# Last differential head split by component, third weight tile split during each norm, first latent weights loaded earlier

**Profiler page.** How to read it: one execution, slowest core, us unless ns; L and a number is a source line. 1 busy time by engine, 2 the same in 40 slices (tenths; PEclk the granted TensorE clock), 3 DMA queues, 4 the chain that set the end, 5 groups by cost and what they waited for, 6 DMA issues and landing times.

```text
span 2958.4 us, 35313 instructions
## 1 busy us (share of the span) xinstructions
PE 2756.4 (93%) x13229; PEld 2190.7 (74%) x13229; DVE 1688.1 (57%) x2247; ACT 1332.5 (45%) x1906; POOL 0.2 (0%) x4
## 2 busy tenths in 40 slices
PE   6999999996799989999998899988899999999998
PEld 4777777774677767877876667666677878878787
DVE  7678888887676534444455635554664424434345
ACT  5666676663323234444443435655334323223233
POOL 0000000000000000000000000000000000000000
PEclk9999999997899989999999899999799999999999
DMA  7311111101445400000022210000211111111112
GB/s 256 105 36 50 44 35 50 50 28 56 164 135 168 128 16 10 16 6 9 6 100 98 75 37 22 22 15 15 100 36 50 45 48 48 45 50 41 52 37 87
DMA packets 218307, 176.75 MB, mean 60 GB/s; under 512 B 9610, under 2 KB 203106, under 8 KB 218210
## 3 DMA queue, kind: packets, MB, share of 16 engines
q1 hardware_dynamic: 216688, 171.07, 18.4%
q10 hardware_dynamic: 1522, 4.37, 0.4%
HBM read 158.12 MB, written 17.30 MB: 59 GB/s over the span
## 4 chain that ended last, share of the span: by engine, by line
PE 79%; DVE 8%; ACT 6%; DVEq 2%; DMA 2%; issue 2%; SPq 1%; ACTq 0%
PE PS L510 18%; PE PS L512 18%; PE PS L511 18%; PE PS L1296 4%; PE PS L1999 4%; PE PS L1269 2%; PE PS L1283 2%; PE PS L1273 1%; PE PS L1989 1%; PE PS L2490 1%; PE PS L2503 1%; PE PS L1960 1%; DMA gated<-in_w_ada 1%; PE PS L2514 1%; DMA activations<-in_ada_w 1%
## 5 line engine op out<-in xcount | busy, mean ns | idle before, releaser
L510 PE MATMUL PS<-h_high,w_high 128*128 128x512 f32 x2096 | 842.9, 402 | 47.7 <-DVE w_low L532 18.4
L511 PE MATMUL PS<-h_low,w_high 128*128 128x512 f32 x2096 | 824.6, 393 | 0.0
L512 PE MATMUL PS<-h_high,w_low 128*128 128x512 f32 x2096 | 824.2, 393 | 0.0
L510 PEld LDWEIGHTS PS<-h_high,w_high 128*128 128x128 f32 x2096 | 398.8, 190 | 147.2 <-issue 43.8
L512 PEld LDWEIGHTS PS<-h_high,w_low 128*128 128x128 f32 x2096 | 398.2, 190 | 85.5
L511 PEld LDWEIGHTS PS<-h_low,w_high 128*128 128x128 f32 x2096 | 398.7, 190 | 80.1 <-issue 1.7
L532 DVE TENSOR_TENSOR w_low<-raw_weights,w_high 128x1024 fp32r<-128x1024 f32 (+2 forms) x156 | 179.5, 1153 | 159.1 <-ACT w_high L527 158.2
L527 ACT ACTIVATE w_high<-raw_weights 128x1024 fp32r<-128x1024 f32 (+2 forms) x156 | 155.9, 1000 | 234.5 <-PE PS L512 232.0
L1373 ACT ACTIVATE residual<-PS,rest 128x1024 f32<-128x1024 f32 x128 | 141.5, 1111 | 179.0 <-DVE rest L1503 179.0
L3065 DVE SCALAR_TENSOR_TENSOR gated<-rest,gated 128x1024 f32<-128x1024 f32 x44 | 56.6, 1286 | 253.2 <-ACT gated L3033 253.2
L850 DVE SCALAR_TENSOR_TENSOR residual<-PS,rest,residual 128x512 f32 (+1 forms) x104 | 76.2, 749 | 153.5 <-PE PS L512 149.0
(11 more groups left out here) (359 smaller groups left out, 4165.2 us busy)
## 6 DMA issues: line engine op xcount, KB each, us to landing
raw_weights<-in_w_in SPq DMA_DIRECT2D x59, 512.0 KB, 4.2
raw_weights<-in_w_up SPq DMA_DIRECT2D x44, 512.0 KB, 3.8
gated<-in_w_ada SPq DMA_DIRECT2D x12, 1536.0 KB, 7.1
raw_weights<-in_w_out SPq DMA_DIRECT2D x24, 512.0 KB, 3.7
residual<-x_kept SPq DMA_DIRECT2D x3, 4096.0 KB, 13.9
rest<-in_ada_w SPq DMA_DIRECT2D x16, 576.0 KB, 4.9
activations<-in_ada_w SPq DMA_DIRECT2D x8, 1024.0 KB, 14.1
x_kept<-residual SPq DMA_DIRECT2D x2, 4096.0 KB, 13.2
```

The costliest lines, as they stand in the source:

```text
L510: e.matmul(out_, wh[:, k, :], xh[:, k, cols], start=first, stop=False)
L511: e.matmul(out_, wh[:, k, :], xl[:, k, cols], start=False, stop=False)
L512: return e.matmul(out_, wl[:, k, :], xh[:, k, cols], start=False, stop=last_k)
```

**Timings so far.**

- time, median of 3: 2965.27 us (2963.93 to 2967.96)
- the profiled execution: its own time, its span: 2960.16 us, 2958.4 us
- mean granted TensorE clock: 0.969
- TensorE (PE) busy: 2756.4 us, 93%
- weight load (PEld) busy: 2190.7 us, 74%
- VectorE (DVE) busy: 1688.1 us, 57%
- ScalarE (ACT) busy: 1332.5 us, 45%
- the chain that ended last, by engine: PE 79%, DVE 8%, ACT 6%, DVEq 2%, DMA 2%, issue 2%, SPq 1%

**Reference program.**

```python
def _modulation(c, ada_w, ada_b):
    mod = jax.nn.silu(c) @ ada_w + ada_b
    shift, scale, gate = jnp.split(mod[:, None, :], 3, axis=-1)
...
def _diff_attention(h, positions, w_in, ..., subln_g, w_out, lambda_init):
    ...
    def block(qb):
        sc = jnp.einsum('bqhcd,bkhcd->bhcqk', qb, k, preferred_element_type=f32) * scale
        p = jax.nn.softmax(sc, axis=-1)
        p = p[:, :, 0] - lam * p[:, :, 1]
        return jnp.einsum('bhqk,bkhd->bqhd', p.astype(v.dtype), v)
    o = _from_blocks(lax.map(block, _to_blocks(q)))
    o = _rmsnorm(o, subln_g) * (1.0 - lambda_init)
    o = o.reshape(b, s, DA_WIDTH) * jax.nn.silu(z)
    return o @ w_out
...
def first_block(x, c, positions, ...):
    for i in range(DEPTH):
        shift, scale, gate = _modulation(c, ada_w[i], ada_b[i])
        h = _rmsnorm(x, norm_g[i]) * (1.0 + scale) + shift
        y = _diff_attention(h, ...) if i % N_MIXERS == 0 else _mla(h, ...)
        x = x + gate * y
    return _rmsnorm(x, final_norm_g)
...
def second_block(x, c, positions, ...):
        ...
        h = _rmsnorm_2(x, g_mix[l]) * (1.0 + scale1) + shift1
        proj = h @ w_in[l]
        ...
        x = x + (1.0 + gate1) * y
        h = _rmsnorm_2(x, g_ffn[l]) * (1.0 + scale2) + shift2
        up = _causal_dwconv(h @ w_up[l], conv_w[l], conv_b[l])
        gate, val = jnp.split(up, 2, axis=-1)
        x = x + (1.0 + gate2) * ((jax.nn.silu(gate) * val) @ w_down[l])
    return _rmsnorm_2(x, g_final)
```

**Modification.** Four things are done.

- The last head of differential attention gets its own code. Scores, maximum and exponential are issued for each component by itself, the combination follows a turn later, and after the last turn TensorE does seven of eight steps of the first two output tiles (`early_pe`) before the last gate. The split of the gated heads and of the first two output weight tiles moves into this head too.
- The units of modulation that ride with the output projection shift by one tile; the first is multiplied on VectorE before the last gate, and unit 6 moves to the latent input.
- At the three norms behind which a projection follows directly (`norm1`, `norm3`, `norm4`), the third weight tile is split during the norm, into the slot that the last output tile has left. In the feed-forward the slots change their roles, and its third tile goes to bank 0.
- The first weights of latent attention are loaded and split during the last gate tiles of the latent input, in separate regions, and the order of banks of the first sets changes.

```diff
-    gate_b = view(h_at, NT, HALF)
+    gate_b = view(h_at + NT * S, NT, HALF)
...
-    mix_stage = [view(at, NT, MCH) for at in (sc_at + 2 * S, g_at, g_at + 5 * S)]
+    mix_stage = [view(at, NT, MCH) for at in (sc_at, g_at, g_at + 5 * S)]
...
             if self.units:
-                for sm, v in self.src_ready:
-                    wait(e, sm, v)
+                e.wait_ge(*self.first_unit_free)
                 mix_load(e, 0, MIX_A)
-                e.wait_ge(self.gl, self.bg + self.kt)
-                mix_load(e, 1, MIX_B)
+                for n in range(6):
+                    e.wait_ge(s["ws_low"], self.tile + n + 1)
+                    e.dma_start(self.raw(n % 2), self.w[:, :, (n + 2) * P:(n + 3) * P]).then_inc(self.full[n % 2], 16)
+                    if n == 1:
+                        e.wait_ge(self.gl, self.bg + self.kt)
+                        mix_load(e, 1, MIX_B)
+                    if n >= 2:
+                        e.wait_ge(s["md_acc"], MIX_M + n - 1)
+                        mix_load(e, n, (MIX_A, MIX_B)[n % 2])
+                return
             with e.Fori(0, 3) as it:
                 for j in range(2):
                     e.wait_ge(s["ws_low"], 2 * it + (self.tile + j + 1))
                     e.dma_start(self.raw(j), self.w[:, :, bass.ds(2 * P * it + (2 + j) * P, P)]).then_inc(self.full[j], 16)
-                    if self.units:
...
-            if self.b == 1:
+            if self.b < 2:
                 self.rest_pe(e)
+                self.unit_pe(e, 0)
             elif self.early:
                 self.first_pe(e)
             else:
...
                     self.tile_pe(e, 2 * it + j, j)
-                    self.unit_pe(e, 2 * it + j)
+                    self.unit_pe(e, 2 * it + (j - 1))
             self.tile_pe(e, 6, 0)
-            self.unit_pe(e, 6)
+            self.unit_pe(e, 5)
...
-            if self.b == 0:
-                e.sem_inc(self.ev, 2)
...
-                mix_products(e, 0, MIX_A, 32)
-                with e.Fori(0, 3) as it:
-                    for j in range(2):
-                        self.tile_dve(e, 2 * it + j, j, True)
-                        mix_out(e, 2 * it + j)
-                        mix_products(e, 2 * it + (j + 1), (MIX_B, MIX_A)[j], 16 * it + (32 + 16 * j))
+                self.tile_dve(e, 0, 0, True)
+                with e.Fori(0, 2) as it:
+                    for i in range(2):
+                        self.tile_dve(e, 2 * it + (i + 1), 1 - i, True)
+                        mix_out(e, 2 * it + i)
+                        mix_products(e, 2 * it + (i + 1), (MIX_B, MIX_A)[i], 16 * it + (32 + 16 * i))
+                self.tile_dve(e, 5, 1, True)
+                mix_out(e, 4)
+                mix_products(e, 5, MIX_B, 64)
             else:
...
                 self.high(e, 1, t)
+                if t == 3:
+                    self.third_high(e)
...
             self.low(e, 1, NT - 1)
+            self.third_low(e)
...
+        def part(q, c):
+            return 8 * END + 2 * q + c
+
+        def pe_score(e, q, c):
+
+            if q == 0 and c == 0:
+                e.wait_ge(qkr, END + 1)
+                e.wait_ge(kcp, 2 * END + 2)
+            e.wait_ge(ex, part(q - 1, c) + 1 if q else 8 * END)
+            own = slice(64 * c, 64 * c + 64)
+            for n in range(2):
+                e.matmul(banks(2 * c + n), QHL[c][:, q * P:(q + 1) * P], KHH[c][:, n * HALF:(n + 1) * HALF],
+                         start=True, stop=False)
+            for n in range(2):
+                last = e.matmul(banks(2 * c + n), QHL[c][own, q * P:(q + 1) * P], KL[own, n * HALF:(n + 1) * HALF],
+                                start=False, stop=True)
+            last.then_inc(sc, 1)
+
+        def pe_last_head(e):
+            h, prev = END, END - 1
+            for q in range(8):
+                pe_score(e, q, 0)
+                if q >= 2:
+                    pe_trans(e, h, q - 2)
+                if q == 2:
+                    pe_v(e, h)
+                pe_score(e, q, 1)
+                if q == 0:
+                    pe_trans(e, prev, 7)
+                if q == 1:
+                    pe_pv(e, prev, 3)
+                if q == 2:
+                    pe_sumsq(e, prev, 1)
+                if q in (3, 5):
+                    pe_pv(e, h, (q - 3) // 2)
+                if q == 6:
+                    pe_sumsq(e, h, 0)
+            pe_pv(e, h, 2, False)
+            mod_pe(e, h + 3, PJ)
+            pe_trans(e, h, 6)
+            pe_trans(e, h, 7)
+            mod_pe(e, HEADS + 3, PJ, gate_b[:, 0, :], 4)
+            pe_pv(e, h, 3)
+            early_parts[0].early_pe(e, 0)
+            pe_sumsq(e, h, 1)
+            early_parts[0].early_pe(e, 1)
+
         def tensor(e):
             pe_first(e)
             pe_head(e, 0, None, 1)
             with e.Fori(1, HEADS - 1) as it:
                 pe_head(e, it, it - 1, it + 1)
-            pe_head(e, HEADS - 1, HEADS - 2, None)
-            pe_trans(e, HEADS - 1, 7)
-            mod_pe(e, HEADS + 3, PJ, gate_b[:, 0, :], 4)
-            pe_pv(e, HEADS - 1, 3)
-            pe_sumsq(e, HEADS - 1, 1)
+            pe_last_head(e)
...
+        def act_exp_part(e, q, c):
+            i = 2 * (q % 2) + c
+            e.wait_ge(mx, part(q, c) + 1)
+            e.activation(E1 if c else E0[q % 2], banks(2 * c, 2), ACT.Exp, bias=negmax[:, i:i + 1], scale=SCALE,
+                         accum_out=rowsum[:, i:i + 1]).then_inc(ex, 1)
+
+        def act_last_head(e):
+            h, prev, nxt = END, END - 1, early_parts[0]
+            for q in range(8):
+                act_exp_part(e, q, 0)
+                if q == 2:
+                    act_v(e, h)
+                act_exp_part(e, q, 1)
+                if q > 0:
+                    act_evac(e, h, q - 1)
+                else:
+                    act_evac(e, prev, 7)
+                if q == 1:
+                    act_o(e, prev, 1)
+                if q == 2:
+                    act_rstd(e, prev, 1)
+                if q in (3, 4):
+                    nxt.first_high(e, q - 3)
+                if q == 5:
+                    act_o(e, h, 0)
+                if q == 6:
+                    act_rstd(e, h, 0)
+            for k in range(3):
+                nxt.g_high(e, k)
+            act_evac(e, h, 7)
+            for k in range(3, 7):
+                nxt.g_high(e, k)
+            act_o(e, h, 1)
+            act_rstd(e, h, 1)
...
+        def dve_max_part(e, q, c):
+            i = 2 * (q % 2) + c
+            e.wait_ge(sc, part(q, c) + 1)
+            e.tensor_reduce(negmax[:, i:i + 1], banks(2 * c, 2), AX.X, ALU.max, negate=True)
+            e.drain()
+            e.tensor_scalar(negmax[:, i:i + 1], negmax[:, i:i + 1], SCALE, None, ALU.mult).then_inc(mx, 1)
+
+        def dve_probs_both(e, q):
+
+            i = 2 * (q % 2)
+            e.wait_ge(ex, part(q, 1) + 1)
+            e.reciprocal(rinv[:, 0:2], rowsum[:, i:i + 2])
+            e.drain()
+            e.tensor_tensor(rinv[:, 2:3], rinv[:, 1:2], neg_lam, ALU.mult)
+            e.tensor_scalar(E0[q % 2], E0[q % 2], rinv[:, 0:1], None, ALU.mult)
+            e.drain()
+            e.scalar_tensor_tensor(E0[q % 2], E1, rinv[:, 2:3], E0[q % 2], ALU.mult, ALU.add).then_inc(pr, 1)
+
+        def dve_last_head(e):
+            h, prev, nxt = END, END - 1, early_parts[0]
+            e.sem_inc(nxt.ev, 2)
+            for q in range(8):
+                dve_max_part(e, q, 0)
+                if q:
+                    dve_probs_both(e, q - 1)
+                if q == 2:
+                    dve_v(e, h)
+                dve_max_part(e, q, 1)
+                if q == 7:
+                    dve_gate(e, h, 0)
+                    dve_probs_both(e, 7)
+                if q > 0:
+                    dve_evac(e, h, q - 1)
+                else:
+                    dve_evac(e, prev, 7)
+                if q < 3:
+                    dve_mod(e, h, q)
+                if q == 3:
+                    dve_gate(e, prev, 1)
+                if 3 <= q <= 6:
+                    dve_last_gate(e, q - 2)
+            mod_out(e, h + 3, 24 + 3 * h, column["ada_b1"] + 3 * h, PJ)
+            nxt.first_low(e, 0)
+            dve_evac(e, h, 7)
+            mod_out(e, HEADS + 3, 20, column["ada_b0"] + 20, PJ, 4)
+            for k in range(7):
+                nxt.g_low(e, k)
+                if k == 3:
+                    nxt.first_low(e, 1)
+            mix_products(e, 0, MIX_A, 32)
+            dve_gate(e, h, 1)
...
+                if i == 1:
+                    mix_load(e, 6, unit_at(6))
+                    e.wait_ge(s["md_acc"], MIX_M + 6)
+                    mix_load(e, 7, unit_at(7))
...
+        def parts_of(i):
+            return (split[0], next_split)[i] if i < 2 else split[(i + 1) % 2]
+
+        def bank_of(i):
+
+            return 6 if i == 2 else 2 * (i % 2)
+
         def act_split(e, i):
             arrived = (full[i % 2], fb[i % 2] + 16 * (i // 2) + 16)
```

(110 more changed lines are left out.)

114 lines of the change are left out of this document (57 added, 57 removed).

**Predicted.** Around the last differential head, TensorE was taken to wait on VectorE and ScalarE. The terms, 2 - 21 + 8 - 13 - 5 = -29 us, gave about 2936 us, range 2916 to 2954.

**Outcome.** Faster: a run takes 1.5% less time than it did.

The changed kernel takes 2920.11 us (median of 4, 2918.4 to 2920.59), against 2966.61 us for the kernel before in the same runs: ratio 0.9847, 95% interval 0.9835 to 0.986, so 46.5 us faster. The forecast was 2936 us, 29 to 30 us faster; the time lies in its range.

The account below looks back on a forecast made before the run.

Parts of the forecast that it names:

- The waits behind the norms: After the norms: three of TensorE's 12 waits for low weight parts (22.5 us in all) should go, saving 13 us.
- The first latent weights: At the start of latent attention: loading these weights earlier removes their 5.7 us cost, saving 5 us.
- The head: Last differential head: split by component, the second maximum runs under the first exponential, but VectorE is serialized; 2 us lost.
- The tail: Last weighting to end of second output tile: 52.3 us falls to 31 with early tile work, saving 21 us.
- New waits: VectorE's first modulation unit before the last gate, 4 us; third output tile's split after the short rest, 4 us.
- The feared slower way: Head serialized on VectorE, TensorE at lower clock through early tiles: head 25 us more, new waits 12; 2985 us, slower 0.06.

**Why the prediction was right, and where it was too small.**

The kernel became 46.5 us faster (2966.61 to 2920.11 us, ratio 0.9847, 0.9835 to 0.986); 29 to 30 were forecast. No single part carries the outcome; the largest is that the third weight tile behind each norm is split during the norm. Put alone into the kernel before, it saves 14.5 us (ratio 0.9951, 0.9934 to 0.9967). The next are the early latent weights (without them the changed kernel takes 10.7 us more, 8.0 of them in the pause before the latent scores), the output tiles ahead of the last gate (10.7 us more without them, of which the trace places 6.3 us in the tail) and the last gate's products two turns later (5 to 6 us alone). Differences to the changed kernel are uncertain by some 6 us.

- **The waits behind the norms, forecast at 13 us: right in cause and near in size, but misread.** Three of the 12 listed waits for low weight parts, 22.5 us in all, were to go, and the part alone gave 14.5 us. But only two of the 12 lie behind a norm, 7.5 us (5.65 and 1.81), and the list fell by 7.0 us with the part alone; at the first norm TensorE waited 2.49 us for ScalarE. Nor do the three norms share equally: in the trace the third gives 7.7 us (the wait of 5.65 us is gone, and with it the slower first matmuls behind it, 0.43 us apart, which were not costed), the second 2.1, the first 1.2, since modulation units on VectorE bound TensorE just behind it. That makes 11.0 us in the trace; the 14.5 by time are uncertain by 5. Leaving this part out of the changed kernel cost 25 us, because the change also moves a modulation unit to the head of VectorE's queue there, and a late split then waits behind two memsets and 5.2 us of products (TensorE: 5.96 us).
- **The first latent weights, forecast at 5 us: mechanism right, term too small; 10.7 us by time, 8.0 in the trace.** The forecast took the one wait that the list names, 5.7 us. With the weights late again that wait is back (5.82 us) and the matmuls behind it take 13.8 us instead of 11.2. From the kernel before to the changed one, the whole pause between the last input tile and the first score fell from 23.7 to 13.1 us: the wait of 5.67 us, 2.9 us of the wait in front of the scores (5.05 to 2.15; not the early weights' doing, since with the weights late again it stayed at 1.51), and 1.9 us of the matmuls between, which behind the pause start 0.43 us apart instead of 0.23. In the rows the mean granted clock of that pause is 0.84 before, part of it at the lower level (1.2 GHz) behind idle time, and 1.00 after, the upper level (2.4 GHz) throughout. The Trainium skill (TensorE: Matmul & The Clock Gate, "Wait — 56ns, not 53.3ns?") gives 426.7 and 215.7 ns between matmuls of 512 columns at the two levels, with which the trace's 0.43 us agrees; its 0.23 us (0.227) lies 5% above.
- **The head, forecast at 2 us lost: wrong; 12.7 us gained** (82.2 to 69.5 us from first score to last weighting). The step that failed: only the split by component was costed, and not that the last gate's products move from turns 1 to 4 to turns 3 to 6. VectorE had waited 6.65 us for their load, and TensorE 9.29 us behind it. That move alone shortens the head by 6.5 us. The delayed weighting is worth nothing: with the old order of a turn the head takes 67.1 us. What remains, some 6 us (8.7 with the old order), lies between heads that differ in the split instructions: one component's maximum takes 1.22 us instead of 2.29 for both, so ScalarE's exponential starts earlier, and TensorE's wait for the exponentials falls from 18.8 us (the move alone) to 10.9 (9.0 with the old order). That split was not run alone, so this last step is argued from the traces, not shown.
- **The tail, forecast to save 21 us: 10.4 us** (from the last weighting to the end of the second output tile, 42.6 to 32.2). The new length was forecast well (31 us); the old one was wrong by 9.7 us, because the chain's row taken as the last weighting (749.81) is that of the seventh of eight turns. With the first two tiles behind the gate again, TensorE waits 4.2 us for the gate and the tail grows by 6.3; the rest of the 10.4 is left for the splits made ahead of the gate, which were not run alone (TensorE's wait behind the gate was 6.82 us before, 3.04 with the early splits only). The misread row did not cancel: the head entered the sum only as 2 us lost, not by its length, so 9.7 us were added to the saving that was forecast. With the right row the same working gives about 20 us faster, some 2946 us, still in the stated range; that the forecast came nearer is luck.
- **New waits, forecast at 8 us: about 5.** The third output tile waits 2.44 us for its split, runs slower behind that wait, and the six tiles take 5.4 us more. The other one, the modulation unit before the gate, cost TensorE nothing: VectorE had the gate and the last low part done at 782.8 us, and TensorE reached them at 783.2 us. The feared slower way, TensorE at its lower clock through the early tiles, did not come: they started 0.23 us apart.

Head, tail and new waits together: 11 us forecast, of which 9.7 from the misread row, and 17.7 in the traces; what filled the gap is the head's 12.7 us. Norms and the pause before the latent scores: 18 forecast, 21.7 in the traces. Of the other 6.4 us, 3.7 lie just behind that pause, where the first 20 score matmuls took 7.57 us before and 4.75 after (in part, since the same stretch varies by 3 us between kernels with the same code there); 2.7 are not explained.

**What to carry to other kernels.**

Before a part is costed, look for what it moves besides: here the move of a load's reader by two turns was worth half of what the new schedule of the head seemed to give. A part that is put in alone and one that is left out of the whole give different numbers when the rest of the change meets it (14.5 and 25 us), so try the part alone before it is credited. Follow a length that enters a forecast to the last of its turns: the row of the seventh of eight cost 9.7 us. Measure a pause from the last useful matmul to the next, not by the one wait that a list names: the matmuls behind it are slower too.

**What was not expected of the hardware.**

A maximum over 1024 elements of PSUM took 1217 ns and one over 2 x 1024 took 2285 ns, so two halves cost VectorE 0.15 us more than the whole. Behind the pause of 5.67 us the 48 matmuls of the first latent sets took 13.0 us; without the pause 11.2.
